# Beginning an expert's first gate-up before its predecessor's last down products, and low keys on 128 rows

## The diff under test

Three things are changed. The low parts of the rotary keys and of the windowed keys are written to both halves of the 128 rows, and the score products read all 128 rows. Each expert's first gate-up products of tile 0 are issued before the down products of the eighth step of the expert before, its hidden tile is made inside the conversion of its second step's weights, and ScalarE copies out all result rows (before, VectorE copied half). The dummy Silu at each expert's head is gone. The distance table moves to rows_b.

```diff
-    m_krl = r("k_rope_lo", [ROPE, S], F32R)
+    m_krl = r("k_rope_lo", [2 * ROPE, S], F32R)
-                    pe.matmul(PS[:, qt, :], m_qr[b][0:ROPE, q], m_krl[:, :], start=False, stop=True)
+                    pe.matmul(PS[:, qt, :], m_qr[b][:, q], m_krl[:, :], start=False, stop=True)
-                    last = pe.matmul(PS[:, r_, 0:hi - lo], s_q[c][rows, half, r_, tok], s_kl[rows, c, lo:hi],
+                    last = pe.matmul(PS[:, r_, 0:hi - lo], s_q[c][:, half, r_, tok], s_kl[:, g, lo:hi],
...
+            def first_gate_up(u, s):
+                pe.wait_ge(lo_g, s * 2 + 6)
+                for k in range(KD):
+                    if k % 4 == 0:
+                        pe.wait_ge(xlo_ev[0], u * 2 + (k // 4 + 1))
+                    last = passes(PS[:, 4, :], f_xh[:, k, 0:P], f_xl[:, k, 0:P],
+                                  f_hg[0][:, k, :], f_lg[0][:, k, :], k == 0, k == KD - 1)
+                last.then_inc(gu0_done, 1)
...
-                to_columns(s0 + (n - 1))
-                if few:
-                    few_to_columns(s0 + (n - 1))
-                before_last()
+                if chained is None:
+                    to_columns(s0 + (n - 1))
+                    before_last()
+                else:
+                    pe.wait_ge(h_ready, (s0 + (n - 1)) * 4 + (2 if few else 4))
+                    before_last()
+                    to_columns(s0 + (n - 1))
+                    if few:
+                        few_to_columns(s0 + (n - 1))
+                    with pe.If(e < NE - 1):
+                        first_gate_up(u + 1, s0 + n)
                 down(s0 + (n - 1), (par0 + n - 1) % 2, False, True)
...
+            def first_step(i, s):
+                hi_gu(s + 1, 1)
+                act.wait_ge(gu0_done, i + 1)
+                act.activation(f_sg[0][:, :], PS[:, 4, 0:FB], ACT.Silu).then_inc(sg0_done, 1)
+                hi_down_whole(s, 0)
...
-                act.activation(f_one[:, :], EPSC[:, :], ACT.Silu)
-                unit(u, s0, 0, MOE_STEPS, kind, True, lambda: unit_x_high(u + 1, 0))
-                rows_out(act, copy, e, turn, kind, 0)
+                unit(u, s0, 0, MOE_STEPS, kind, True, lambda: unit_x_high(u + 1, 0), chained=True)
+                with act.If(e < NE - 1):
+                    first_step(e + (NE * turn + 1), s0 + MOE_STEPS)
+                rows_out(act, copy, e, turn, kind)
...
+            def first_step(i, s):
+                def hidden():
+                    dve.wait_ge(sg0_done, i + 1)
+                    tt(f_h[0][:, :], f_sg[0][:, :], PS[:, 4, FB:2 * FB], ALU.mult).then_inc(h0_ready, 1)
+                lo_gu(s + 1, 1, hidden)
+                lo_down(s, 0)
...
-                rows_out(dve, dve.tensor_copy, e, turn, kind, 1)
+                with dve.If(e < NE - 1):
+                    first_step(e + (NE * turn + 1), s0 + MOE_STEPS)
```

More of the change, by code:

```diff
@@ L93, in build_trunk @@
     EPSC = small("eps", 1)
-    f_one = small("table_load", 1)
     CNT = small("counts", NE + 1, I32)
@@ L194, in build_trunk @@
     r = Region(RAW + 16 * PLACE, 229344)
-    s_kl = r("swa_kT_lo", [P, 2, S], F32R)
+    s_kl = r("swa_kT_lo", [P, KVH, S], F32R)
     s_v = r("swa_v", [P, NT, KVH * HD])
-    s_dist = r("distance", [P, SPAN])
+    s_dist = XG[1][:, 0:SPAN]
     s_snk, s_sk8 = r("sink", [P, QH]), r("sink8", [P, QH])
@@ L271, in build_trunk @@
         xg_ready = [sem(f"xg_ready{i}") for i in range(2)]
+        gu0_done, sg0_done, h0_ready = sem("gu0_done"), sem("sg0_done"), sem("h0_ready")
         yo_ready, y_free, y_all, lsg_ready = sem("yo_ready"), sem("y_free"), sem("y_all"), sem("lsg_ready")
@@ L297, in shares, with steps @@
             return (k,) if nt == 1 and not few else (k // 2, k // 2)
-        def steps(eng, s0, par0, n, step, more):
+        def steps(eng, s0, par0, n, step, more, peel=0):
             assert more or n % 2
@@ L305, in steps, with rows_out @@
             step(s0 + 1, 1 - par0, 1, True)
-            with eng.Fori(0, (n - 2) // 2) as j:
+            with eng.Fori(0, (n - 2 - peel) // 2) as j:
                 step(s0 + (j * 2 + 2), par0, 2, True)
                 step(s0 + (j * 2 + 3), 1 - par0, 2, True)
+            for i in range(n - peel, n):
+                step(s0 + i, (par0 + i) % 2, 2 if i + 1 < n else 3, True)
             if n % 2:
                 step(s0 + (n - 1), par0, 2, more)
-        def rows_out(eng, copy, e, turn, kind, half):
+        def rows_out(eng, copy, e, turn, kind):
             nt, few = kind
@@ L318, in rows_out @@
             for t in range(nt):
-                last = copy(GB[1 - t][:, half * 512:(half + 1) * 512], PS[:, 2 * t + half, :])
+                for half in range(2):
+                    last = copy(GB[1 - t][:, half * 512:(half + 1) * 512], PS[:, 2 * t + half, :])
             if few:
-                for j in (2 * half, 2 * half + 1):
+                for j in range(4):
                     last = copy(GB[0][0:FEW, j * FB:(j + 1) * FB], PS[FEW * j:FEW * (j + 1), 2, 0:FB])
-            last.then_inc(yo_ready, 1)
+            last.then_inc(yo_ready, 2)
         def by_count(eng, n, body):
@@ L401, in _ @@
             sp.wait_ge(out_free, 2)
-            sp.dma_start(s_dist[:, :], a["distance"]).then_inc(ld_sc, 16)
+            sp.wait_ge(xT_tr, 4 * NT)
+            sp.dma_start(s_dist, a["distance"]).then_inc(ld_sc, 16)
             gain(s_snk[:, :], a["swa_sink"][0], ld_sc)
@@ L587, in scores @@
                     pe.matmul(PS[:, qt, :], m_qr[b][:, q], m_kr[:, :], start=False, stop=False)
-                    pe.matmul(PS[:, qt, :], m_qr[b][0:ROPE, q], m_krl[:, :], start=False, stop=True)\
+                    pe.matmul(PS[:, qt, :], m_qr[b][:, q], m_krl[:, :], start=False, stop=True)\
                         .then_inc(sc_done, 1)
@@ L637, in unit_x, with unit @@
                     last.then_inc(xu_tr[t], 1)
-            def unit(u, s0, par0, n, kind, source, more, free, before_last, b_behind_a=False):
+            def first_gate_up(u, s):
[6 more added lines that the diff above has]
+                last.then_inc(gu0_done, 1)
+            def unit(u, s0, par0, n, kind, source, more, free, before_last, b_behind_a=False, chained=None, e=None):
                 nt, few = kind
@@ L652, in unit, with to_columns @@
                     pe.sem_inc(xu_tr[1], 2)
-                def to_columns(s):
+                def to_columns(s, after_first=False):
                     for t in range(nt):
-                        pe.wait_ge(h_ready, s * 4 + (1 if few else (t + 1) * four[0]))
+                        if after_first and t == 0:
+                            pe.wait_ge(h0_ready, chained + 1)
+                        else:
+                            pe.wait_ge(h_ready, s * 4 + (1 if few else (t + 1) * four[0]))
                         for c in range(2):
@@ L661, in to_columns @@
                                                 IDN[:, :])
+                            if after_first and c == 0 and kind == ONE:
+                                last.then_inc(gu_done, 2)
                         last.then_inc(ht_tr, two[0])
@@ L692, in step @@
                 def step(s, par, which, nxt):
+                    ahead = which == 0 and chained is not None
                     if which:
-                        to_columns(s - 1)
+                        to_columns(s - 1, which == 1 and chained is not None)
                     pe.wait_ge(lo_g, s * 2 + 6)
-                    for t in range(nt):
+                    for t in range(1 if ahead else 0, nt):
                         if which == 0:
@@ L702, in step @@
                                           f_hg[par][:, k, :], f_lg[par][:, k, :], k == 0, k == KD - 1)
-                        last.then_inc(gu_done, two[0])
+                        last.then_inc(gu_done, 2 if ahead else two[0])
                     if few:
@@ L715, in step @@
                                                  start=k == 0, stop=k == 3)
-                        last.then_inc(gu_done, 1)
+                        last.then_inc(gu_done, 2 if ahead else 1)
                     if which:
@@ L780, in swa_scores @@
                 half, c = g % 2, g // 2
-                rows = slice(half * HD, half * HD + HD)
                 lo, hi = max(0, t - 1) * P, min(NT, t + 2) * P
@@ L897, in expert @@
                 unit(e + (U_MOE + NE * turn), e * MOE_STEPS + (S_MOE + turn * NE * MOE_STEPS), 0, MOE_STEPS, kind,
-                     source, True, free, next_x)
+                     source, True, free, next_x, chained=e + NE * turn, e=e)
             pe.wait_ge(xg_ready[0], 16)
             unit_x(0)
+            first_gate_up(U_MOE, S_MOE)
             with pe.Fori(0, NE) as e:
@@ L906, in _ @@
             with pe.If(most > 2 * P):
+                first_gate_up(U_MOE + NE, S_MOE + NE * MOE_STEPS)
                 with pe.Fori(0, NE) as e:
@@ L1022, in unit_x_high, with hi_down_whole, unit @@
                         .then_inc(xhi_ev[t], 1)
```

(99 more changed lines are left out.)

## The program it belongs to

```python
def swiglu(h, w_gate, w_up, w_down):
    return (jax.nn.silu(h @ w_gate) * (h @ w_up)) @ w_down

# mla, one block of 128 queries
s = (jnp.einsum('bqhd,bkhd->bhqk', qn, k_nope)
     + jnp.einsum('bqhd,bkd->bhqk', qr, k_rope))
# swa, one block
s = jnp.einsum('bqgrd,bkgd->bgrqk', qb, kb).astype(jnp.float32) * scale
# moe: EXPERT_DIM = 2048, N_EXPERTS = 8, TOP_K = 2
for e in range(N_EXPERTS):
    y = y + combine[:, e:e + 1] * swiglu(t, w_gate[e], w_up[e], w_down[e])
```

## Baseline

| What | Value |
|---|---|
| time, median of 3 (lowest to highest) | 1687.88 us (1685.22 to 1692.29) |
| the profiled execution: its time, its span | 1692.7 us, 1690.9 us |
| PE busy | 1551.0 us (92%) |
| DVE busy | 1050.5 us (62%) |
| ACT busy | 868.0 us (51%) |
| chain that ended last | PE 82%, DVE 7%, ACT 4%, issue 4%, DMA 3% |
| idle time of ACT before hi_gu, ended by DMA raw_gu | 28.1 us |
| ACT_TABLE_LOAD of L1167 | 8, together 10.3 us |

### One profiled run, no edit

The page is one execution under the profiler, slowest core; times in us unless marked ns, Lnnn a source line. Parts: engine busy times, 40 slices in busy tenths (PEclk is TensorE's granted clock), DMA queues, the critical chain, the costliest instruction groups (busy, mean ns, idle before and its releaser), DMA issues.

```text
span 1690.9 us, 21900 instructions
## 1 busy us (share of the span) xinstructions
PE 1551.0 (92%) x7626; PEld 1119.5 (66%) x7627; DVE 1050.5 (62%) x1524; ACT 868.0 (51%) x1375; POOL 84.1 (5%) x70
## 2 busy tenths in 40 slices
PE   7999998999999999989897899898989898989991
PEld 3455546888878888844376676666768686777670
DVE  3256435454565445358824676776768797878875
ACT  2344413444354343347712665666667676676762
POOL 1000000000000000003400001001010101010000
PEclk9999999999999999979996899999999999999996
DMA  6200042554454550110004566676689898986764
GB/s 235 112 0 1 1 199 93 192 200 176 160 199 177 195 199 18 50 53 1 1 25 160 216 273 240 245 279 236 267 326 372 339 378 318 363 345 252 297 234 175
DMA packets 54916, 321.31 MB, mean 190 GB/s; under 512 B 7760, under 2 KB 8656, under 8 KB 21072
## 3 DMA queue, kind: packets, MB, share of 16 engines
q1 hardware_dynamic: 50112, 307.54, 47.5%
q0 software_dynamic: 4752, 13.11, 2.2%
HBM read 312.24 MB, written 12.58 MB: 192 GB/s over the span
## 4 chain that ended last, share of the span: by engine, by line
PE 82%; DVE 7%; ACT 4%; issue 4%; DMA 3%; ACTq 0%; SPq 0%; DVEq 0%; POOL 0%; POOLq 0%
PE PS L523 20%; PE PS L525 19%; PE PS L524 19%; PE PS L626 3%; PE PS L713 3%; PE PS L573 2%; PE PS L687 2%; PE PS L609 2%; PE PS L538 2%; PE PS L660 2%; PE PS L805 2%; DMA raw_gu<-in_moe_gu 2%; PE PS L790 1%; PE PS L791 1%; ACT hi_gu L914 1%
## 5 line engine op out<-in xcount | busy, mean ns | idle before, releaser
L1219 DVE TENSOR_TENSOR lo_gu<-raw_gu,hi_gu 128x1024 fp32r<-128x1024 f32 x348 | 405.2, 1221 | 98.8 <-ACT hi_gu L914 97.6
L914 ACT ACTIVATE hi_gu<-raw_gu 128x1024 fp32r<-128x1024 f32 x348 | 342.0, 1052 | 36.1 <-DMA raw_gu<-in_moe_gu 28.1
L523 PE MATMUL PS<-hi_gu,xT_hi 128*128 128x512 f32 x864 | 350.8, 406 | 1.2 <-issue 1.2
L524 PE MATMUL PS<-lo_gu,xT_hi 128*128 128x512 f32 x864 | 341.9, 396 | 0.0
L525 PE MATMUL PS<-hi_gu,xT_lo 128*128 128x512 f32 x864 | 341.6, 395 | 0.0
L1219 DVE TENSOR_TENSOR lo_down<-raw_down,hi_down 128x1024 fp32r<-128x1024 f32 x172 | 205.3, 1219 | 95.3 <-ACT hi_down L914 95.2
L525 PEld LDWEIGHTS PS<-hi_gu,xT_lo 128*128 128x128 f32 x864 | 165.3, 191 | 36.5
L523 PEld LDWEIGHTS PS<-hi_gu,xT_hi 128*128 128x128 f32 x864 | 165.8, 192 | 34.2 <-issue 1.7
L524 PEld LDWEIGHTS PS<-lo_gu,xT_hi 128*128 128x128 f32 x864 | 166.2, 192 | 32.5
L523 PE MATMUL PS<-hi_down,hT_hi 128*128 128x512 f32 x432 | 172.4, 399 | 6.5 <-DVE hT_lo L1219 6.5
L914 ACT ACTIVATE hi_down<-raw_down 128x1024 fp32r<-128x1024 f32 x172 | 175.2, 1050 | 0.8
(11 more groups left out here) (223 smaller groups left out, 1864.4 us busy)
## 6 DMA issues: line engine op xcount, KB each, us to landing
raw_gu<-in_moe_gu SPq DMA_DIRECT2D x130, 1024.0 KB, 6.7
raw_down<-in_moe_down SPq DMA_DIRECT2D x64, 1024.0 KB, 7.0
raw_gu<-in_ffn_gu SPq DMA_DIRECT2D x44, 1024.0 KB, 5.1
raw_down<-in_ffn_down SPq DMA_DIRECT2D x22, 1024.0 KB, 4.8
w_qkv<-in_swa_w_qkv SPq DMA_DIRECT2D x6, 1024.0 KB, 8.5
mla_wo<-in_mla_w_o SPq DMA_DIRECT2D x1, 4096.0 KB, 12.8
swa_wo<-in_swa_w_o SPq DMA_DIRECT2D x2, 2048.0 KB, 7.8
y<-expert_rows SPq DMA_DIRECT2D x4, 1024.0 KB, 9.3
```

The lines of the kernel that those rows point to most:

```text
L523: pe.matmul(dst, xh, wh, start=start, stop=False)
L524: pe.matmul(dst, xh, wl, start=False, stop=False)
L914: return act.activation(dst, src, ACT.Copy)
L1219: return tt(dst, src, hi.bitcast(F32), ALU.subtract)
```

## Measured

Slower: a run takes 2.7% more time than it did.

The changed kernel takes 1733.63 us (median of 4, 1730.28 to 1736.51) beside 1687.22 us for the kernel before: ratio 1.027, 95% interval 1.024 to 1.0299. It is 46 us slower where 41 us less was forecast. The profiled execution has a span of 1734.7 us.

The account below looks back on a forecast made before the run. TensorE was taken to set the pace in all three places. 1688 - 12 - 9 (low keys) + 2 (VectorE's copies) - 20 (boundaries) = 1649 us, a few less for unnamed gaps: 1646 us, range 1622 to 1668.

Parts of the forecast that it names:

- the low keys: Windowed and latent attention scores: products all over 128 rows avoid turns between heights; 12 and 9 us less.
- VectorE's copies: The copies that the change adds on VectorE, claimed to cost about 2 us.
- the boundaries between experts: Expert loop: the new order removes TensorE's waits between experts, 24 of 27 us less 4 us new, 20 us.
- unnamed gaps: Expert loop: a gap at each boundary not named by a wait adds a few us of gain, 1649 to 1646 us.
- 9 were counted: Latent attention: 64 turns around products over 64 rows make 6 to 12 us; 9 us counted, as TensorE waits little.
- half of the 24 us: Windowed attention: 128 score products make 24 us of TensorE time; 12 us counted, as VectorE lies near the critical path.
- 24 us of waits removed: Expert loop: 20.2 us before the first transpose and 6.5 us at the last down products go almost wholly; 24 of 27 us.
- 4 us of new ones: Expert loop: part of the shorter boundaries comes back as waiting for raw_gu, 4 us.
- The fear that the weight transfers would take the gain back: Expert loop: weights already arrive at up to 378 GB/s and ScalarE waited 28 us, so shorter boundaries partly return as waits.
- The one way to a slower kernel that was named: Expert loop: transfers bound it, both down and gate-up products wait at boundaries, VectorE's copies added; about 1700 us, chance 0.02 slower.

## Looking back

### Why the prediction was wrong

The forecast was 1646 us, from 21 us less for the low keys, 2 us more for VectorE's copies, 20 us less for the boundaries between experts and 3 for unnamed gaps. The kernel took 1733.6 us, 46 us more than before.

**Main cause.** The change enlarged the code of the expert loop, and TensorE and VectorE could no longer keep it: at six of the seven boundaries between experts one or both stand still for 12 to 18 us, while packets come on the instruction queues (22 and 34 between 1040 and 1700 us; none in the loop before from 1040 to 1640 us). The loop has three bodies, of which the one for two full tiles is never run here. With it left out of the changed kernel's loop on every engine, the executed work being the same, the time was 1650.5 us, 0.9751 of before in place of 1.027: 88 us for code alone. The other way round, one more unused body on TensorE and VectorE in the kernel before, old order and all, gave 1809.9 us, 1.07 of before. In the kernel before with the low keys, where no code was fetched again, leaving the unused body out changed nothing (1668.1 us beside 1669.4 us).

**The low keys: right, slightly low.** The forecast estimated, from the pace of products of 512 columns, that two products of 256 columns would start 0.12 us apart once all read 128 rows; before, over 128 and 64 rows in turn, they started 0.31 us apart. The changed kernel's timeline has the 0.12 us:

```profile
785.49 0.28 PE L818 MATMUL PS<-swa_kT_lo,swa_qT 128*128 128x256 f32 x1
785.61 0.28 PE L817 MATMUL PS<-swa_kT_hi,swa_qT 128*128 128x256 f32 x1
785.73 0.28 PE L818 MATMUL PS<-swa_kT_lo,swa_qT 128*128 128x256 f32 x1
```

The low rotary product went from 491 to 397 ns, and the stretch from the first to the last of them from 121.3 to 109.4 us, 12 us where 9 were counted. In the windowed attention half of the 24 us was counted, since VectorE lies close behind. TensorE's busy time there fell from 97.9 to 74.8 us, and the stretch from the first to the last score product from 106.9 to 96.5 us, 10 us where 12 were counted. VectorE's wait for the scores fell from 19.1 to 6.7 us, and TensorE's wait for the normalised probabilities rose from 7.8 us to:

```profile
PE PS L862 <- DVE swa_probs L1603: 18.3, 12, 3.6
```

With the keys changed alone the kernel took 1669.4 us, 22 us less by the ratio (19 net were forecast).

**The order at the boundary: a gain where the code stays resident, but with more new waits.** The forecast counted 24 us of waits removed less 4 us of new ones, 20 us. With the low keys and without the unused body, the old order took 1668.1 us and the new one 1650.5 us, 16 us by the ratios. TensorE's wait for the hidden tile fell from 18.7 to 1.9 us and that of the last down products from 6.5 to 2.6 us, some 21 of the 24 us. Two new waits came, 12 us in place of 4: for xT_lo, the low part of the next expert's rows, 5.3 us, and for xT_few, its rows of the narrow part, 7.0 us. The wait for hT_few, the hidden tile of the narrow part, stayed as forecast (9.6 and 9.7 us). The waits named here would give some 8 us; what the rest of the 16 us consists of was not taken apart. The fear that the weight transfers would take the gain back was not borne out: ScalarE's wait for raw_gu is 32.6 us in the old order and 34.7 us in the new.

**The step that failed** is the sum itself: its terms priced what each instruction waits for, and took it for granted that instructions arrive. Fetching them again stood at nothing, and measured 88 us. VectorE's first_step, in the diff above, and its two peeled steps are written out in each of the three bodies. The trace before also held the clue that the code had been resident: 28 and 24 instruction packets, none of them from 1040 to 1640 us. Without this term the forecast would have looked exact: the ratio 0.9751 is 42 us less, and 41 were forecast. That is in part luck, since the low keys gave 3 us more and the boundaries some 7 us less than their terms, and leaving the body out may itself have given up to 4 us, within the intervals. The one way to a slower kernel that was named, with transfers bounding the loop (1700 us), was another mechanism than the one that acted.

**Shares.** With the body left out on TensorE alone the kernel took 1712.1 us, on VectorE and ScalarE alone 1691.2 us, on all 1650.5 us. So by the ratios VectorE's overflow (with ScalarE's full loop) alone costs 63 us and TensorE's alone 41 us over the last; they overlap where both stall at one boundary. ScalarE has no stall of its own: its longest idle time put down to "issue", that is to no wait that the profile shows, is 0.7 us in the loop. And the unused copy on TensorE and VectorE alone raised the packets of q14, the second instruction queue, from 24 to 60, as many as in the changed kernel.

**Left open.** VectorE's loop grew by a third (238 to 316 instructions). TensorE's grew only from 1598 to 1613 and begins 48 instructions later, and yet its 12 to 18 us gaps came. Whether the length or the place of the code tipped it was not tried. No run left the body out on VectorE without ScalarE, whose loop grew by 8, so that ScalarE costs nothing is read from traces and not from a time of its own.

### What to carry to other kernels

Count the instructions of a loop's whole body on each engine, unused branches too, before writing anything out in it once more: with several specialised bodies each peeled step is paid for several times. The signature of overflow (code that no longer stays with its engine) is here a gap released by "issue" at the loop's back edge, with packets on the instruction queues long after the first pass. Where only the size of the code is in doubt, leave out a branch that the data never takes: it changes no executed work and prices the code alone.

### What the runs showed of the hardware

**Code that is jumped over counts.** Loops of 935 and 1598 instructions on TensorE and up to 238 on VectorE ran with almost no packet after the first passes; loops of 2271 instructions on TensorE, and of 316 and 319 on VectorE, were fetched at the boundaries again and again. The changed kernel's 1613 on TensorE were fetched only around the experts with the narrow part (no packet of q8 from 1280 to 1580 us, where only the body of one tile runs). A packet of q8, which brings TensorE's code (57 in place of 27 when TensorE alone keeps the unused body), is 16 KB (0.93 MB in 57); one of q14, which brings VectorE's, is 8 KB (0.49 MB in 60). The Trainium skill, in "Runtime: NRT & Kernel Launch", section "Instruction fetch mechanics", gives 32 KiB of instruction memory for most engines and 128 KiB for TensorE, in blocks of 16 KiB, and says that a taken branch to a target outside the window has to fetch it before execution goes on. The traces agree on the block of TensorE and on the stall; the packets of q14 are half that size. The same section of the Trainium skill calls the prefetch purely sequential, with a window of two pages. For TensorE the traces do not bear that window out: the loop before, 1598 instructions long, jumped back six times between 1040 and 1640 us without one packet. Nor do its sizes, 512 instructions and 2048 for TensorE, tell by themselves when a loop overflows: the counts of 316 and 1613 lie below them.

**A stall is long.** In the changed kernel the fetches cost TensorE 12.2 to 18.3 us and VectorE 11.8 to 12.6 us each, with 4 to 6 packets of q8 beside TensorE's.

**The clock pays too.** Behind its own stalls TensorE runs at half clock for a while. The changed kernel by stretches: from and to, length, busy us (instructions) of TensorE, its weight loads, VectorE, ScalarE and GpSimd, then the granted clock, the DMA share and GB/s:

```profile
1027.00:1039.20 12.20, 0.10 (x4) 0.00 (x0) 1.09 (x1) 2.46 (x6) 2.99 (x3) 0.67 0.27 86
1039.20:1043.00 3.80, 3.13 (x20) 2.17 (x24) 0.49 (x2) 0.00 (x0) 0.97 (x1) 0.50 0.11 39
...
1277.90:1283.00 5.10, 5.09 (x13) 4.10 (x14) 2.45 (x3) 4.17 (x5) 1.94 (x2) 0.50 0.60 171
```

After 12.2 us of idleness the granted clock is 0.50 (1.2 GHz, the lower level) for the next 3.8 us, and after 18.3 us for 5.1 us. A shorter wait did the same in the kernel before, where this stretch follows 3.4 us of idleness:

```profile
1258.80:1264.00 5.20, 5.16 (x13) 4.12 (x14) 4.66 (x5) 4.17 (x5) 3.48 (x2) 0.50 0.98 339
```

Over the whole run the granted clock is 0.943, before 0.962. TensorE's busy time in the expert loop, some 4130 products in either trace, is 689.9 us in the changed kernel (912 to 1700 us) and 672.5 us with the unused body left out (912 to 1613.6 us); so an estimated 17 of the 88 us are the same products at the lower clock.

**A change of height costs about 0.19 us.** Products of 256 columns in turn over 128 and 64 rows start 0.31 us apart, all over 128 rows 0.12 us. In the latent attention 32 products over 64 rows among those over 128 cost 12 us, which is 0.19 us again for each of 64 changes. Products over 64 rows one behind the other were not measured.
